# Normed queries rotated first and scaled by the root last, with the norm weights folded into the rotary tables

## The chip, the cores and the metric

The kernel runs on one core of a Trainium2 chip. The metric is device time in microseconds (us). Five engines work beside each other, each through its own list of instructions in order: TensorE (PE; its weight loads are shown as PEld), VectorE (DVE), ScalarE (ACT), GpSimd (POOL) and SyncE (SP, which issues transfers). They wait for each other through semaphores. In the views, L604 is line 604 of the kernel.

## The reference

One layer of a transformer for 1024 latent tokens (the `x` rows) and 256 context tokens, width 1024, all in float32. What matters here is the projection and what is done to the queries of the second head group:

```python
def rmsnorm(x, g):
    xf = x.astype(jnp.float32)
    y = xf * lax.rsqrt(jnp.mean(xf * xf, axis=-1, keepdims=True) + EPS)
    return (y * g.astype(jnp.float32)).astype(x.dtype)

def rope_rotate(x, ang):            # q = half of x's last axis; cos, sin of ang
    a, b = x[..., :q], x[..., q:]
    return jnp.concatenate([a * cos - b * sin, a * sin + b * cos], axis=-1)

p = h @ w_in                        # dq, dk, dv, gq, gk, gv are slices of p
gq = rmsnorm(gq.reshape(b, L, 8, 64), q_g)
gk = rmsnorm(gk.reshape(b, L, 2, 64), k_g)
dq, dk = rope_2d(dq, ang_row, ang_col), rope_2d(dk, ang_row, ang_col)
gq, gk = rope_2d(gq, ang_row, ang_col), rope_2d(gk, ang_row, ang_col)
```

`rope_2d` rotates the first 32 entries of a head by the token's row and the last 32 by its column. After this come two kinds of attention, an output projection with a norm, and a mixture of 64 experts of which each token takes 8, plus a shared one.

## The kernel before

The kernel has three stages on the same engines: `front` (modulation, norms, projection, rotation; to about 345 us), `attention` (to about 805 us) and `tail` (output projection, router, experts; to the end).

In `front` the projection is cut into five chunks of columns, in the order of `CH`: 8 key heads (c = 0), the 2 normed key heads with their values (c = 1), the 8 normed query heads (c = 2), 8 plain query heads (c = 3), values (c = 4). Each chunk is worked on for one tile of 128 tokens after the other. A pair of chunk and token tile is a unit; there are 46, and 20 to 27 are the normed queries, 28 to 35 the plain ones. The order is written out by hand: each engine runs a loop over the same iteration number n, and what stands in its list at n is:

- TensorE: `products(n)`, 24 matmuls of 512 columns for a normed query unit (for each of 8 slices k of the weights, three products of high and low parts), then `t_qk(n-2)`, four transposes of a rotated unit, and in some iterations matmuls for the modulation (`psM`, `psB`). The first unit of a chunk waits at each k for the low part of that slice (`s_wl`, L785).
- ScalarE: `out_chunk(n)` copies the product out of PSUM into one of two `qk_rows` buffers (it waits for the rotation two units back), then `turned_high(n-2)`. At n = 24 and n = 27 it makes the high parts of the next chunk's weights (`w_high`).
- VectorE: at n = 24 and n = 27 the low parts of the next chunk's weights (`w_low`, L580); then `head_squares(n)` (squares and sum per head, L604 and L605), `turned_low(n-2)` (L594), `rotary(n)`, and in every fourth iteration a bias add (L575) from whose result TensorE spreads a modulation row (L847).
- GpSimd: for each normed unit an add and a power, which give the root `hss[:, n % 2, 1]` (L280, L283).
- SyncE: issues the stores of the turned tiles and the loads of weight slices. There are four raw buffers, so the load of slice m waits for the low part of slice m - 4 (L324). The loads for k = 6 and 7 of chunk 3 stand at n = 27.

In `rotary` the normed units first multiply by the root and then by the norm's weights, both in place:

```python
dve.wait_ge(s_rr, n_normed(n) + 1)
step(nc.vector.tensor_tensor(X, X, hss[:, n % 2, 1, 0:nh].unsqueeze(2).broadcast_to([P, nh, HD]), ALU.mult))
step(nc.vector.tensor_tensor(X, X, gain[:, int(kind == "kv")].unsqueeze(1).broadcast_to([P, nh, HD]), ALU.mult))
```

Then come the cosine multiply (L627), four sine multiplies of swapped quarters (L633) and the add (L635), which signals `s_rope`. `step` makes the next VectorE instruction wait until its own has written. `vv` ("values") holds the token rows until they are transposed, and later the values.

Of the kernel before, what the change touches and what calls it, by code (L numbers as in the profile page):

```python
# [19 lines left out]
P = 128  # L20
# [86 lines left out]
def front(b, st, block, a, ident, rows, nlam, mhalf, vv, first, s_q, s_k, q_d, k_d, scores):  # L107
# [71 lines left out]
    with ExitStack() as ph:  # L179
# [86 lines left out]
        def n_turned(n):  # L266
            return sum(1 for m in turned if m < n)

        def n_normed(n):
            return sum(1 for m in normed if m < n)  # L270
# [269 lines left out]
        def _(dve):  # L540
# [57 lines left out]
            def head_squares(n):  # L598
# [5 lines left out]
                step(nc.vector.scalar_tensor_tensor(J, X, 1.0 / HD, X, ALU.mult, ALU.mult))  # L604
                nc.vector.tensor_reduce(hss[:, n % 2, 0, 0:nh], J, AX.X, ALU.add).then_inc(s_hv, 1)  # L605

            def rotary(n):
                c, t = units[n]
                kind = CH[c][2]
                nh = heads[kind]  # L610
                dve.wait_ge(s_che, n + 1)
                if n == 0:
                    dve.wait_ge(s_rt, 48)
                else:
                    dve.wait_ge(s_rope, n_turned(n))
                X = qk[:, n % 2, 0:nh * HD].rearrange("p (h d) -> p h d", d=HD)
                if n in normed:
                    dve.wait_ge(s_rr, n_normed(n) + 1)
                    step(nc.vector.tensor_tensor(X, X, hss[:, n % 2, 1, 0:nh].unsqueeze(2).broadcast_to([P, nh, HD]), ALU.mult))
                    step(nc.vector.tensor_tensor(X, X, gain[:, int(kind == "kv")].unsqueeze(1).broadcast_to([P, nh, HD]), ALU.mult))  # L620
                if n_turned(n) >= 2:
                    dve.wait_ge(s_T, turn_no["qk", turned[n_turned(n) - 2]] + 1)
                Y = t1[:, n_turned(n) % 2, 0:nh * HD]
                if t < NC:
                    nc.vector.tensor_copy(Y, qk[:, n % 2, 0:nh * HD]).then_inc(s_rope, 1)
                    return
                nc.vector.tensor_tensor(Y.rearrange("p (h d) -> p h d", d=HD), X, rt[:, t - NC, 0:1, :].broadcast_to([P, nh, HD]), ALU.mult)  # L627
                X5 = qk[:, n % 2, 0:nh * HD].rearrange("p (h f s d) -> p f h s d", f=2, s=2, d=16)
                T5 = t2[:, 0:nh * HD].rearrange("p (h f s d) -> p f h s d", f=2, s=2, d=16)
                S5 = rt[:, t - NC, 1, :].rearrange("p (f s d) -> p f s d", f=2, s=2)  # L630
                for f in range(2):
                    for s_ in range(2):
                        ins = nc.vector.tensor_tensor(T5[:, f, :, s_], X5[:, f, :, 1 - s_], S5[:, f, s_:s_ + 1].broadcast_to([P, nh, 16]), ALU.mult)  # L633
                step(ins)
                nc.vector.tensor_tensor(Y, Y, t2[:, 0:nh * HD], ALU.add).then_inc(s_rope, 1)  # L635
# [46 lines left out]
            for n in range(TOGETHER, NU + LAG):  # L682
                if n < NU:
                    c, t = units[n]
                    if n == last_of[c] and c + 1 < len(CH):
                        for k in range(PRE, KD):
                            w_low(c + 1, k)
                    if n == first_of[c] + 4 and c + 1 < len(CH):
                        for k in range(PRE):
                            w_low(c + 1, k)  # L690
                    if n > TOGETHER:
                        for k in range(KD):
                            for _, g, j in turns_within(n, k):
                                h_low(g, j)
                    if n in normed:
                        head_squares(n)
                if n == 6:
                    turned_low(2)
                    rotary(4)
                    turned_low(3)  # L700
                    rotary(5)
                elif n == 7:
                    turned_low(4)
                    rotary(6)
                    turned_low(5)
                    rotary(7)
                else:
                    for m in turned_after(n):
                        turned_low(m)
                    if n < STEADY:  # L710
                        rotary(n - 2)
                    elif n < NU and n in turned:
                        rotary(n)
                if n in MODS and MODS[n] % 4 == 3:
                    mod_part(EARLY + MODS[n] // 4)
                if n in SPREADS and LATER[SPREADS[n]][0] != B2:
                    j = SPREADS[n]
                    r, half = LATER[j]
                    R = rows[:, r, half * MC:(half + 1) * MC]
                    dve.wait_ge(s_mt, EARLY + j + 1)  # L720
                    dve.wait_ge(s_gains, 48)
                    if r == A2:
                        nc.vector.scalar_tensor_tensor(R, psB[:], 1.0, R, ALU.add, ALU.mult).then_inc(s_row, 1)
                    else:
                        nc.vector.tensor_tensor(R, psB[:], R, ALU.mult).then_inc(s_row, 1)
# [1812 lines left out]
```

## Time and profile before

| | us |
|---|---|
| median of 3 runs | 1963.21 (1961.21 to 1963.92) |
| profiled execution, its own time | 1959.93 |
| span in its profile | 1958.1 |
| TensorE busy | 1840.1 (94%) |
| VectorE busy | 1263.5 (65%) |
| ScalarE busy | 1123.9 (57%) |
| GpSimd busy | 764.8 (39%) |

The span is from the first to the last instruction; the execution's own time is 1.83 us longer. Busy time of TensorE counts matmuls that overlap, so 94% says that it seldom stands still, not that it is at its peak. Shares over the whole span mix three stages with different limits, so the stage of the change has to be read by itself.

### The profile page before, as it was taken

Reading aid. Unit: us, or ns where it says so; the run is one execution under the profiler, and the core shown is the slowest. Engines: PE = TensorE matmul, PEld = TensorE weight load, DVE = VectorE, ACT = ScalarE, POOL = GpSimd, SP = SyncE. Lnnn points to the kernel's source line nnn. Section 1 sums busy time; section 2 is a strip of 40 time slices with the busy share of each in tenths; the row PEclk is TensorE's granted clock in tenths of the full one; section 3 lists DMA queues with packets and bytes.
Section 4 is the critical chain, followed back from the end, with each engine's and each line's share of the span. In section 5 each row is a group of like instructions: output and inputs, shape, how many; then the busy total and the mean of one; then the engine's idle time right before and its main releaser. Section 6 shows DMA issues by size and latency. Waiting matters only on the chain.

```text
span 1958.1 us, 42271 instructions
## 1 busy us (share of the span) xinstructions
PE 1840.1 (94%) x12504; PEld 977.4 (50%) x12505; DVE 1263.5 (65%) x2134; ACT 1123.9 (57%) x1544; POOL 764.8 (39%) x1115
## 2 busy tenths in 40 slices
PE   6899899998999999898988999999989999999995
PEld 3677677665666566675644333333333333333332
DVE  3567741556888655475454777777757777777766
ACT  3632222665666566422323777777767777777772
POOL 1112101210111110044453666666656666666652
PEclk9999999999999999998989999999999999999998
DMA  8365562524443131288436989799999999999975
GB/s 317 114 197 180 175 209 44 144 59 126 103 119 87 33 89 30 98 197 150 99 94 219 331 288 330 250 336 334 334 337 348 297 344 348 304 350 343 311 243 204
DMA packets 154071, 416.80 MB, mean 213 GB/s; under 512 B 22177, under 2 KB 77345, under 8 KB 129105
## 3 DMA queue, kind: packets, MB, share of 16 engines
q1 hardware_dynamic: 94466, 302.87, 44.2%
q0 software_dynamic: 49808, 95.89, 20.8%
q10 hardware_dynamic: 9712, 16.99, 2.7%
q8 instruction: 43, 0.70, 0.2%
q14 instruction: 42, 0.34, 0.1%
HBM read 351.50 MB, written 83.67 MB: 222 GB/s over the span
## 4 chain that ended last, share of the span: by engine, by line
PE 41%; DMA 11%; DVE 2%; issue 2%; SPq 1%; POOL 1%; ACT 1%; POOLq 0%; DVEq 0%; ACTq 0%
PE ps_rg L2339 19%; PE ps_d L2355 9%; DMA w_experts_gate_up<-in_w_exp_up 8%; PE ps_y L2248 3%; PE ps_y L2323 3%; PE ps_rg L2267 2%; DMA x_in<-in_tokens 1%; PE ps_d L2286 1%; PE ps_rg L2365 1%; SPq L1503 1%; PE ps_d L2248 1%; PE ps_rg L2258 0%; DMA e_token<-slot_scratch,e_slot_row 0%; DMA gathered<-h_scratch,e_gather_index 0%; PE ps_rg L2342 0%
## 5 line engine op out<-in xcount | busy, mean ns | idle before, releaser
L2339 PE MATMUL ps_rg<-weight_slabs,gatheredT 128*32 128x512 f32 x3456 | 511.2, 596 | 0.1
L2342 PE MATMUL ps_rg<-w_experts_gate_up,gatheredT 128*32 (+1 forms) x1152 | 510.2, 596 | 0.0
L2109 DVE COPY weight_slabs<-w_experts_gate_up 128x1024 f32 x576 | 378.9, 719 | 60.1 <-PE ps_rg L2339 40.9
L1849 ACT ACTIVATE weight_slabs<-w_experts_gate_up 128x1024 f32 x288 | 304.7, 1059 | 71.2 <-PE ps_rg L2339 51.6
L2339 PEld LDWEIGHTS ps_rg<-weight_slabs,gatheredT 128*32 128x32 f32 x3456 | 135.7, 110 | 312.7 <-issue 302.6
L1019 DVE TENSOR_REDUCE neg_max<-ps_scores 128x1 f32<-128x1280 f32 x128 | 190.1, 1489 | 143.2 <-PE ps_scores L1034 143.0
L2117 DVE COPY weight_slabs<-w_experts_down 128x1024 f32 x288 | 194.3, 716 | 124.8 <-PE ps_rg L2339 120.8
L2355 PE MATMUL ps_d<-weight_slabs,e_actT 128*32 128x512 f32 x1728 | 261.6, 595 | 2.2 <-ACT weight_slabs L1855 2.2
L2359 PE MATMUL ps_d<-w_experts_down,e_actT 128*32 x576 | 260.6, 595 | 0.0
L1855 ACT ACTIVATE weight_slabs<-w_experts_down 128x1024 f32 x144 | 152.3, 1058 | 49.4 <-PE ps_rg L2339 45.5
L1742 POOL DMA_INDIRECT y_scratch<-e_y,e_target_index x72 | 137.9, 1916 | 108.4 <-DMA y_scratch<-e_y,e_target_index 49.4
L1714 POOL COPY e_weight<-gathered 128x1 f32 (+3 forms) x288 | 144.5, 502 | 58.6 <-POOL e_weight L1714 57.9
L1014 ACT ACTIVATE probs<-ps_scores,neg_max 128x1280 f32<-128x1280 f32 x92 | 122.3, 1329 | 76.1 <-DVE neg_max L1019 76.0
L1253 PE MATMUL ps_scores<-ident,probs 128*128 128x128 f32 x920 | 138.0, 278 | 20.9 <-DVE probsT L1179 8.6
L2355 PEld LDWEIGHTS ps_d<-weight_slabs,e_actT 128*32 128x32 f32 x1728 | 71.3, 110 | 171.7 <-issue 169.0
L1132 ACT ACTIVATE probsT<-ps_scores 128x512 f32<-128x512 f32 x184 | 109.3, 595 | 74.7 <-PE ps_scores L1253 72.3
L1253 PEld LDWEIGHTS ps_scores<-ident,probs 128*128 128x128 f32 x920 | 102.4, 141 | 81.8 <-ACT probsT L1132 45.6
L789 PE MATMUL ps_chunk<-w_in_high,hT_high 128*128 128x512 f32 (+1 forms) x336 | 130.0, 387 | 8.8 <-DVE w_in_low L580 4.6
L789 PE MATMUL ps_chunk<-w_in_low,hT_high 128*128 128x512 f32 (+1 forms) x336 | 123.8, 369 | 0.0
L789 PE MATMUL ps_chunk<-w_in_high,hT_low 128*128 128x512 f32 (+1 forms) x336 | 123.8, 368 | 0.0
L2342 PEld LDWEIGHTS ps_rg<-w_experts_gate_up,gatheredT 128*32 128x32 f32 x1152 | 121.1, 110 | 0.5
L1701 POOL DMA_INDIRECT e_token<-slot_scratch,e_slot_row x76 | 88.8, 1168 | 67.1 <-POOL e_slot_row L1698 64.9
(352 smaller groups left out, 3181.9 us busy)
## 6 DMA issues: line engine op xcount, KB each, us to landing
w_experts_gate_up<-in_w_exp_gate SPq DMA_DIRECT2D x64, 1024.0 KB, 7.3
w_experts_gate_up<-in_w_exp_up SPq DMA_DIRECT2D x64, 1024.0 KB, 10.3
w_experts_down<-in_w_exp_down SPq DMA_DIRECT2D x64, 1024.0 KB, 10.7
w_mod_later<-in_w_mod ACTq DMA_DIRECT2D x32, 512.0 KB, 4.8
w_mod_first<-in_w_mod SPq DMA_DIRECT2D x4, 2048.0 KB, 18.2
w_in_raw<-in_w_in SPq DMA_DIRECT2D x32, 256.0 KB, 5.7
y_scratch<-in_k_zeros SPq DMA_DIRECT2D x16, 512.0 KB
k_high_low<-k_scratch POOLq DMA_DIRECT2D x8, 640.0 KB, 5.0
```

The lines of the kernel that those rows point to most:

```text
L789: last = nc.tensor.matmul(bank(n)[:, 0:w], H[:, k, tok], W[:, m % WR, 0:w], start=(k + i == 0), stop=(k == KD - 1 and i == 2))
L1019: nc.vector.tensor_reduce(nm[:, n % 4:n % 4 + 1], S[:, span(u, r)], AX.X, ALU.max, negate=True).then_inc(s_m, 1)
L1253: last = nc.tensor.transpose(pT(u, kt)[:, j * P:(j + 1) * P], probs(u, j)[:, kt * P:(kt + 1) * P], ident[:])
L1714: nc.gpsimd.tensor_copy(wt[u][rows_q], xg[u][rows_q, ds(((e >> (6 * q)) & 63) + D, 1)]).then_inc(X["weight"], 1)
L1849: act.activation(slab[:, (v + j) % SLABS, 0].rearrange("p (a m) -> p a m", a=2), gate_up_part(ring_gu, gate_up_slot(w), j), ACT.Copy).then ...
L1855: act.activation(slab[:, (v + s) % SLABS, 0], down_row(down_slot(w), s), ACT.Copy).then_inc(X["cA"], 1)
L2109: last = nc.vector.tensor_copy(slab[:, (v + j) % SLABS, q - 1].rearrange("p (a m) -> p a m", a=2), gate_up_part(ring_gu, gate_up_slot(w), j))
L2117: last = nc.vector.tensor_copy(slab[:, (v + s) % SLABS, q - 1], down_row(down_slot(w), s))
L2339: last = nc.tensor.matmul(psR[tile(q)], xT[m][:, k, tile(q)], W, start=(k == 0), stop=(k == KD - 1))
L2342: last = nc.tensor.matmul(psR[tile(0)], xT[m][:, k, tile(0)], gate_up_chunk(ring_gu, slot, k), start=(k == 0), stop=(k == KD - 1))
L2355: last = nc.tensor.matmul(psD[tile(q), h], aT_e[:, s, tile(q)], slab[:, (v + s) % SLABS, q - 1, cols], start=(s == 0), stop=(s == 1))
L2359: last = nc.tensor.matmul(psD[tile(0), h], aT_e[:, s, tile(0)], down_row(slot, s, h * 512, 512), start=(s == 0), stop=(s == 1))
```

## The change

The table of cosines and sines is multiplied by the norm's weights once, into a part of `vv` that is free by then; the sine table takes the weights of the partner entry. Normed query units then rotate the raw rows with these tables and multiply by the root at the end. The normed keys (c = 1) and the plain heads are as before.

```diff
+            tq = vv[:, 0:NT, 0:2 * HD].rearrange("p t (a d) -> p t a d", a=2)
+
+            def gain_tables():
+                dve.wait_ge(s_T, turn_no["h", 2, KD - 1] + 1)
+                g = gain[:, 0]
+                nc.vector.tensor_tensor(tq[:, :, 0], rt[:, :, 0], g.unsqueeze(1).broadcast_to([P, NT, HD]), ALU.mult)
+                G5 = g.rearrange("p (f s d) -> p f s d", f=2, s=2)
+                S5 = rt[:, :, 1].rearrange("p t (f s d) -> p t f s d", f=2, s=2)
+                Q5 = tq[:, :, 1].rearrange("p t (f s d) -> p t f s d", f=2, s=2)
+                for f in range(2):
+                    for s_ in range(2):
+                        ins = nc.vector.tensor_tensor(Q5[:, :, f, s_], S5[:, :, f, s_],
+                                                      G5[:, f, 1 - s_].unsqueeze(1).broadcast_to([P, NT, 16]), ALU.mult)
+                step(ins)
+
+            def rotary_normed(n):
+                t, nh = units[n][1] - NC, heads["q"]
+                X = qk[:, n % 2].rearrange("p (h d) -> p h d", d=HD)
+                Y = t1[:, n_turned(n) % 2]
+                Yh = Y.rearrange("p (h d) -> p h d", d=HD)
+                dve.wait_ge(s_hv, n_normed(n) + 1)
+                dve.wait_ge(s_T, turn_no["qk", turned[n_turned(n) - 2]] + 1)
+                nc.vector.tensor_tensor(Yh, X, tq[:, t, 0:1].broadcast_to([P, nh, HD]), ALU.mult)
+                X5 = qk[:, n % 2].rearrange("p (h f s d) -> p f h s d", f=2, s=2, d=16)
+                T5 = t2[:].rearrange("p (h f s d) -> p f h s d", f=2, s=2, d=16)
+                S5 = tq[:, t, 1].rearrange("p (f s d) -> p f s d", f=2, s=2)
+                for f in range(2):
+                    for s_ in range(2):
+                        ins = nc.vector.tensor_tensor(T5[:, f, :, s_], X5[:, f, :, 1 - s_], S5[:, f, s_:s_ + 1].broadcast_to([P, nh, 16]), ALU.mult)
+                step(ins)
+                step(nc.vector.tensor_tensor(Y, Y, t2[:], ALU.add))
+                dve.wait_ge(s_rr, n_normed(n) + 1)
+                nc.vector.tensor_tensor(Yh, Yh, hss[:, n % 2, 1, 0:nh].unsqueeze(2).broadcast_to([P, nh, HD]), ALU.mult).then_inc(s_rope, 1)
+
             def rotary(n):
...
                 X = qk[:, n % 2, 0:nh * HD].rearrange("p (h d) -> p h d", d=HD)
+                if kind == "q" and n in normed:
+                    rotary_normed(n)
+                    return
                 if n in normed:
...
                         rotary(n - 2)
                     elif n < NU and n in turned:
                         rotary(n)
+                if n == first_of[2] - 1:
+                    gain_tables()
                 if n in MODS and MODS[n] % 4 == 3:
                     mod_part(EARLY + MODS[n] // 4)
```

## Rows read from the trace of the kernel before

**Rows 1.** The chain that ended last: shares of the span by engine, then by line.

```profile
PE 41%; DMA 11%; DVE 2%; issue 2%; SPq 1%; POOL 1%; ACT 1%; POOLq 0%; DVEq 0%; ACTq 0%
PE ps_rg L2339 19%; PE ps_d L2355 9%; DMA w_experts_gate_up<-in_w_exp_up 8%; PE ps_y L2248 3%; PE ps_y L2323 3%; PE ps_rg L2267 2%; DMA x_in<-in_tokens 1%; PE ps_d L2286 1%; PE ps_rg L2365 1%; SPq L1503 1%; PE ps_d L2248 1%; PE ps_rg L2258 0%; DMA e_token<-slot_scratch,e_slot_row 0%; DMA gathered<-h_scratch,e_gather_index 0%; PE ps_rg L2342 0%
```

**Rows 2.** Stretch: length, busy PE, PEld, DVE, ACT, POOL; PEclk, DMA share, GB/s.

```profile
221.00:225.00 4.00, 4.00 (x12) 3.12 (x12) 2.41 (x5) 1.67 (x4) 0.00 (x0) 0.63 0.42 131
225.00:345.00 120.00, 119.00 (x564) 91.19 (x563) 48.75 (x95) 29.47 (x51) 12.18 (x20) 1.00 0.53 152
```

**Rows 3.** TensorE timeline, 191 to 262 us: start, length, instruction [idle before it, releaser].

```profile
205.48 0.63 PE L754 MATMUL ps_turn<-ident,rope_a 128*128 128x128 f32 x4 [0.27 <-DVE rope_a L635]
212.81 0.63 PE L754 MATMUL ps_turn<-ident,rope_a 128*128 128x128 f32 x4 [1.24 <-DVE rope_a L635]
220.64 0.79 PE L789 MATMUL ps_chunk<-w_in_high,hT_high 128*128 128x512 f32 x1 [4.63 <-DVE w_in_low L580]
```

**Rows 4.** TensorE timeline right behind the last of these waits.

```profile
...
224.31 0.39 PE L789 MATMUL ps_chunk<-w_in_high,hT_high 128*128 128x512 f32 x1
...
226.15 0.39 PE L789 MATMUL ps_chunk<-w_in_low,hT_high 128*128 128x512 f32 x1
```

**Rows 5.** VectorE timeline of one normed query unit.

```profile
181.86 0.69 DVE L604 SCALAR_TENSOR_TENSOR rope_b<-qk_rows 128x512 f32<-128x512 f32 x1
...
183.19 0.68 DVE L594 SCALAR_TENSOR_TENSOR turned_low<-ps_turn,turned_high 128x512 fp32r<-128x512 f32 x1
185.40 0.69 DVE L619 TENSOR_TENSOR qk_rows<-qk_rows,head_squares 128x512 f32<-128x512 f32 x1 [1.53 <-POOL head_squares L283]
...
186.85 0.69 DVE L627 TENSOR_TENSOR rope_a<-qk_rows,rope_table 128x512 f32<-128x512 f32 x1
187.46 0.89 DVE L633 TENSOR_TENSOR rope_b<-qk_rows,rope_table 128x128 f32<-128x128 f32 x4
188.38 0.69 DVE L635 TENSOR_TENSOR rope_a<-rope_a,rope_b 128x512 f32<-128x512 f32 x1
189.18 0.69 DVE L604 SCALAR_TENSOR_TENSOR rope_b<-qk_rows 128x512 f32<-128x512 f32 x1
```

**Rows 6.** GpSimd timeline: the power for that unit.

```profile
183.63 1.64 POOL L283 TENSOR_TENSOR head_squares<-head_squares,minus_half_eps 128x8 f32<-128x8 f32 x1
```

**Rows 7.** Timeline at iterations 19 to 21: bias add and the spread that uses it.

```profile
166.62 0.68 DVE L575 TENSOR_TENSOR h_exact<-ps_mod,b_mod_rows 128x512 f32<-128x512 f32 x1
...
170.66 1.02 PE L847 MATMUL ps_spread<-h_exact,part_spread 128*128 128x512 f32 x2
```

**Rows 8.** ScalarE timeline: copy of one normed query chunk.

```profile
191.38 0.60 ACT L462 ACTIVATE qk_rows<-ps_chunk 128x512 f32<-128x512 f32 x1 [3.44 <-PE ps_chunk L789]
```

**Rows 9.** Timelines of VectorE, SyncE and ScalarE around the long wait.

```profile
219.90 2.49 DVE L580 TENSOR_TENSOR w_in_low<-w_in_raw,w_in_high 128x512 fp32r<-128x512 f32 x4
...
220.61 0.95 SPq L325 DMA_DIRECT2D w_in_raw<-in_w_in  x2
...
223.31 1.28 ACT L420 ACTIVATE w_in_high<-w_in_raw 128x512 fp32r<-128x512 f32 x2 [13.74 <-DMA w_in_raw<-in_w_in]
...
223.97 1.34 DVE L580 TENSOR_TENSOR w_in_low<-w_in_raw,w_in_high 128x512 fp32r<-128x512 f32 x2 [1.59 <-ACT w_in_high L420]
```

**Rows 10.** Timeline of GpSimd and VectorE early in the front, both busy.

```profile
46.97 0.56 POOL L283 TENSOR_TENSOR sum_squares<-sum_squares,minus_half_eps 128x1 f32<-128x1 f32 x1
47.08 1.28 DVE L580 TENSOR_TENSOR w_in_low<-w_in_raw,w_in_high 128x512 fp32r<-128x512 f32 x2
...
50.30 1.29 DVE L580 TENSOR_TENSOR w_in_low<-w_in_raw,w_in_high 128x512 fp32r<-128x512 f32 x2
...
51.12 0.88 POOL L283 TENSOR_TENSOR sum_squares<-sum_squares,minus_half_eps 128x1 f32<-128x1 f32 x1
```

**Rows 11.** Landing times of one tile's (w_in_raw) loads: 150 to 235 us, whole span.

```profile
DMA to landing us min/median/max: 2.7/3.4/6.5
...
DMA to landing us min/median/max: 2.4/4.6/12.4
```

## The prediction

> **What bounds the kernel now.** I read the chain of waits first. TensorE has its largest share, but the chain adds up to only 59% of the span [rows 1]. It is followed back from the end and does not reach the stage that the change edits, so it says nothing of that stage. Next I took the busy time by stretch: from 225 to 345 us TensorE works 119.0 of 120 us [rows 2]. Whatever makes TensorE late before 225 us is carried through the whole of that stretch, and the stages behind it start from what it finishes.
>
> So the question is whether TensorE waits while the normed query units (20 to 27) are worked on. Its timeline has three waits there: 0.27 us and 1.24 us for the rotated rows of VectorE, and 4.63 us for a low part of the weights [rows 3]. That low part too is VectorE's. In program order it stands at iteration 27, behind the rotation of unit 26, so VectorE is late by its backlog and not by the weights. After the long wait TensorE runs at the lower of its two levels: the granted clock from 221 to 225 us is 0.63 [rows 2]. From 220.64 to 224.31 us nine matmuls start, 3.67 us; the eight from 224.31 to 226.15 take 1.84 us, 0.23 each [rows 3, 4]. Nine at 0.23 would be 2.07, so the low clock costs 1.60 us. An idle time in the timeline counts from the end of a matmul of 0.39 us [rows 4], but the next could have started after 0.23, so each of the three waits is 0.16 longer than it says. In all TensorE loses 0.43 + 1.40 + 4.79 + 1.60 = 8.22 us here.
>
> The cause is VectorE's pitch. A normed unit goes from 181.86 to 189.18 us, 7.32 [rows 5]: 1.33 for squares and sum, 2.21 from the low-part instruction to the multiply by the root, 1.45 for that multiply and the gain multiply, 0.61 for the cosine, 0.92 for four sine multiplies, 0.80 for the add and the wait behind it. Of the 2.21 it idles 1.53 for the root that GpSimd makes [rows 5]. TensorE's two transposes of rows 3 stand 7.33 apart, VectorE's pitch; without the wait of 1.40 TensorE would have needed 5.93 for that unit. VectorE is the slower of the two, and its backlog grows from unit to unit.
>
> **The change, part by part.**
> Removed: one gain multiply of 128x512 in each of eight units, half of 1.45, that is 0.72 each [rows 5]. The other multiplies are the same instructions with other operands.
>
> Moved: the multiply by the root goes to the end. The idle 1.53 is filled, if the root is there when the add is done. The new unit is 1.33 (squares, sum) + 0.68 (low part: 2.21 less 1.53) + 0.61 (cosine) + 0.92 (sines) + 0.72 (add, which the next waits for, as the root's multiply does now) + 0.80 (root multiply and the wait behind it) = 5.06 us. The last multiply would start 4.26 after the unit's start, at 186.12 in the unit of rows 5; the root is done at 183.63 + 1.64 = 185.27 [rows 6]. That leaves 0.85, and in units 20 and 21, whose low parts are of narrow key units, some 0.4 less. The wait is hidden behind the cosine, sines and add. GpSimd's own two instructions do not move against the sum. The two waits written into the new function ask for things already done: the sum, and the transposes of the unit two earlier, which TensorE runs right behind the chunk.
>
> Added: the gain tables, once, at the end of iteration 19: one multiply of 512 and four of 128 elements in each partition. By the cosine and sine steps they take 0.61 + 0.92 = 1.53 us [rows 5]. The least they can take is that, since nothing overlaps them; from above I allow 3, as their strided tile has no row. Behind them on VectorE stand the bias add (L575), which starts at 166.62 and ends at 167.30, and unit 20. The spread matmul that needs it starts at 170.66, held by nothing [rows 7], so 1.53 fits into 3.36. Unit 20 starts 1.53 late, at 168.75, and the saving of 2.26 per unit has made that good after one unit. Their waits are for transposes long past.
>
> With 5.06 a unit VectorE has caught up with TensorE by unit 22 or 23, and is then paced by the chunk copies of ScalarE (0.60 each [rows 8]). I follow it to the place of the long wait. TensorE ends unit 26's chunk at 205.21 (205.48 less 0.27 [rows 3]). Copy until 205.9, VectorE from 206.0, rotated by 206.0 + 4.26 + 0.69 = 210.95. The low parts start when the rotation ends, and the one that TensorE asks for is done about 0.7 later, at 211.7 (now the load that waits for it is issued 0.71 after 219.90 [rows 9]). TensorE comes there at 216.01 - 0.16 - 0.43 - 1.40 = 214.0. No wait, so no low clock.
>
> What is late next: the weight slices for k = 6 and 7 of the same chunk. Their loads are issued only when the low part of k = 2 is done (220.61 now), land so that ScalarE starts on them at 223.31, and VectorE follows at 223.97 [rows 9]. The same steps from 211.7 put the low part of k = 6 at 211.7 + 2.7 + 0.66 + 0.7 = 215.8. TensorE comes to k = 6 at 214.0 + 12 x 0.23 = 216.8. It fits by 1.0 us. ScalarE holds unit 27's copy behind these slices, as it does now, and unit 27's transposes come a whole unit later.
>
> The sum: 8.22 us saved, nothing paid on the path. The profiled execution took 1959.93 us, so 1951.7 for it. The median of the runs is 1963.21, 3.3 above it; the same saving gives 1955.0.
>
> **Where the root could come late.** Now GpSimd's power runs while VectorE idles; after the change it runs beside multiplies with both inputs in SBUF. Such pairs stand early in the trace. A power that takes 0.56 us took 0.88 when it came at 51.12 into two such VectorE instructions (from 50.30, 1.29 for the two): GpSimd is held. The other way round, the power at 46.97 was running when a VectorE pair started at 47.08, and that pair took 1.28, no longer than the pair from 50.30 [rows 10]. So VectorE is not held by a power under way. Here the power starts at 183.63, within the low-part instruction (183.19 to 183.87), whose one input is PSUM, so it has begun before the cosine multiply.
> The Trainium skill ("SBUF — State Buffer", section "Who interferes with whom") says that a VectorE instruction with two SBUF inputs and a GpSimd instruction that reads SBUF exclude each other, and that the one issued first keeps the port for its whole length. The trace agrees for GpSimd behind VectorE (0.88 for 0.56) and not for VectorE behind a power (1.28 and 1.29). By that rule the first rival below would be the result.
>
> **Rivals.**
> First, *nothing is hidden*: the power holds the cosine multiply back until it ends, or is itself kept out until the add. Then only the gain multiply goes, and a unit takes 7.32 - 0.72 = 6.60. Seven units (20 to 26) gain 5.04, less 1.53 for the tables: VectorE starts the low parts at 219.90 - 3.5 = 216.4, the one in question is done at 217.1, TensorE has come at 214.0. A wait of 3.1 and the low clock (1.6) remain of 8.22: 3.5 saved, 1959.7. For it: the 0.88. Against: the 1.28.
> Second, *the 8 us are absorbed later*: some later wait ends at the same time as before and grows by what came early; 1963.2. For it: the chain does not tie this stage to the end, and 8% of it is waits for expert weights [rows 1]. Against: those transfers, like the loads of attention, are issued behind semaphores of the work itself, so they move with it, and TensorE has no slack to 345 us.
> Third, *slower: the slices for k = 6 come late*. The 1.0 us hold only for a landing in 2.7 us. Between 150 and 235 us landings of this tile took 2.7 to 6.5, over the whole front up to 12.4 [rows 11]. At 12.4 the slice is 9.7 later than reckoned, TensorE waits 8.7 and pays 1.6 for the clock: 10.3 lost against 8.2 gained, 1965.3. It decides from a landing of about 10.3 us on. For it: that maximum. Against: the queue is nearly idle there, and the slice took 2.7 in the same place now. At 6.5 the cost would be 2.8 and the clock, a saving of about 4.
> That the change does not do what it says would show as a multiply by the root still ahead of the cosine; the program order excludes it.
>
> **How the numbers follow.** Forecast as worked out 0.68, nothing hidden 0.15, absorbed 0.11, late slices 0.06. The time is 1955.0. Its own range is 1952.5 to 1957.5: the runs spread by 2.7 us, the tables may cost more, and the waits may not go to the last tenth. The range to 8 in 10 runs from 1952 up to 1960.5, into the first rival. A difference under 0.2% (3.9 us) cannot be told from none here. Faster: 0.68 and about half of the first rival with some late slices, 0.77; same 0.17; slower 0.06.
>
> **What would show it.** VectorE: units 22 to 26 some 5 us from squares to the last multiply, idle until ScalarE's copy and not until GpSimd; no idle time ahead of the root multiply. TensorE: none of the three waits of rows 3, granted clock 1.00 from 205 to 225 us, and unit 28's end near 218 instead of 226. The end of the front, the start of attention and the end of the program all about 8 us earlier. I am wrong if VectorE waits for GpSimd ahead of the last multiply or its cosine multiply grows to 2 us (first rival), if TensorE waits at k = 6 (third), or if 225 to 345 moves by 8 us and the end does not (second).

## The result, and the profile after

| | before | changed |
|---|---|---|
| median of 6 runs each | 1962.97 us (1961.21 to 1965.87) | 1950.36 us (1945.61 to 1955.56) |
| profiled execution, its own time | 1959.93 us | 1950.90 us |
| span in its profile | 1958.1 us | 1949.1 us |

The ratio is 0.9937, interval 0.9917 to 0.9957: the change made the kernel faster. By the medians it saved 12.6 us where 8.2 were forecast, and 1950.36 lies 1.6 us below the low end of the forecast range (1952.0). The two profiled executions differ by 9.0 us.

The stretch of the change, by busy time (length, busy PE, PEld, DVE, ACT, POOL, PEclk, DMA share, GB/s), in the changed kernel:

```profile
205.00:221.00 16.00, 16.00 (x81) 12.42 (x80) 12.59 (x26) 6.95 (x12) 3.67 (x4) 1.00 0.60 192
221.00:225.00 4.00, 4.00 (x20) 3.27 (x19) 3.93 (x9) 0.01 (x1) 0.00 (x0) 1.00 0.48 141
225.00:345.00 120.00, 118.80 (x572) 89.48 (x570) 43.72 (x79) 32.47 (x54) 11.48 (x20) 1.00 0.48 138
```

TensorE has no idle time from 205 to 225 us, and its granted clock from 221 to 225 is 1.00, the level of 2.4 GHz, where it was 0.63 [rows 2]. Its timeline in the changed kernel, at the four transposes of each of units 23 to 27 and at slices k = 2 and k = 6 of unit 28, which come between units 25 and 26:

```profile
197.92 0.60 PE L793 MATMUL ps_turn<-ident,rope_a 128*128 128x128 f32 x4
...
205.87 0.60 PE L793 MATMUL ps_turn<-ident,rope_a 128*128 128x128 f32 x4
...
211.78 0.60 PE L793 MATMUL ps_turn<-ident,rope_a 128*128 128x128 f32 x4
...
214.78 0.39 PE L828 MATMUL ps_chunk<-w_in_high,hT_high 128*128 128x512 f32 x1
...
217.50 0.39 PE L828 MATMUL ps_chunk<-w_in_high,hT_high 128*128 128x512 f32 x1
...
218.86 0.60 PE L793 MATMUL ps_turn<-ident,rope_a 128*128 128x128 f32 x4
...
224.80 0.60 PE L793 MATMUL ps_turn<-ident,rope_a 128*128 128x128 f32 x4
```

No line has a bracket: all three waits of [rows 3] are gone. From unit 24's transposes to unit 27's TensorE takes 18.9 us (205.87 to 224.80); before it took 27.1 (205.48 to 232.59). That is 8.2 us, but it is not what the forecast sum of 8.22 adds up: this stretch starts behind the first of the three waits (0.43), and it ends behind a fourth, which the prediction did not count. In the kernel before, unit 23's transposes, the last product ahead of unit 27's transposes, and these:

```profile
197.12 0.60 PE L754 MATMUL ps_turn<-ident,rope_a 128*128 128x128 f32 x4
...
232.08 0.39 PE L789 MATMUL ps_chunk<-w_in_low,hT_high 128*128 128x512 f32 x1
232.59 0.63 PE L754 MATMUL ps_turn<-ident,rope_a 128*128 128x128 f32 x4
```

TensorE stands idle there from 232.47 to 232.59, 0.12 us (too short for a bracket), or 0.28 by the prediction's way of counting. From unit 23's transposes to unit 27's, a stretch that holds all four waits, it took 35.5 us before (197.12 to 232.59) and takes 26.9 now (197.92 to 224.80): 8.6 us saved. All profiles with the front of the kernel before have 35.0 to 35.6 there, all with that of the changed kernel 26.9. That the shorter stretch gives just the forecast figure is chance.

VectorE's timeline in the changed kernel: the tables at the end of iteration 19, the bias add behind them, unit 20's start, cosine multiply and last multiply, the start of unit 21, then unit 23 from its squares to its last multiply:

```profile
167.39 0.68 DVE L612 TENSOR_TENSOR values<-rope_table,head_gains 128x512 f32<-128x512 f32 x1
167.99 0.89 DVE L618 TENSOR_TENSOR values<-rope_table,head_gains 128x128 f32<-128x128 f32 x4
168.91 0.69 DVE L575 TENSOR_TENSOR h_exact<-ps_mod,b_mod_rows 128x512 f32<-128x512 f32 x1
169.52 0.68 DVE L604 SCALAR_TENSOR_TENSOR rope_b<-qk_rows 128x512 f32<-128x512 f32 x1
...
171.12 0.69 DVE L629 TENSOR_TENSOR rope_a<-qk_rows,values 128x512 f32<-128x512 f32 x1
...
173.41 0.69 DVE L639 TENSOR_TENSOR rope_a<-rope_a,head_squares 128x512 f32<-128x512 f32 x1
174.21 0.69 DVE L604 SCALAR_TENSOR_TENSOR rope_b<-qk_rows 128x512 f32<-128x512 f32 x1
...
185.73 0.69 DVE L604 SCALAR_TENSOR_TENSOR rope_b<-qk_rows 128x512 f32<-128x512 f32 x1 [1.04 <-ACT qk_rows L462]
...
187.66 0.68 DVE L629 TENSOR_TENSOR rope_a<-qk_rows,values 128x512 f32<-128x512 f32 x1
188.26 0.89 DVE L635 TENSOR_TENSOR rope_b<-qk_rows,values 128x128 f32<-128x128 f32 x4
189.18 0.69 DVE L637 TENSOR_TENSOR rope_a<-rope_a,rope_b 128x512 f32<-128x512 f32 x1
189.91 0.69 DVE L639 TENSOR_TENSOR rope_a<-rope_a,head_squares 128x512 f32<-128x512 f32 x1
```

The tables cost 1.52 us (167.39 to 168.91). Unit 20 takes 4.69 us to the start of unit 21. In unit 23 the last multiply starts 4.18 after the squares, with no wait ahead of it, and the unit itself had to wait 1.04 for ScalarE's copy: VectorE is no longer the slower of the two. GpSimd's powers for units 20 and 23 of the changed kernel:

```profile
171.28 2.03 POOL L283 TENSOR_TENSOR head_squares<-head_squares,minus_half_eps 128x8 f32<-128x8 f32 x1
...
187.50 1.64 POOL L283 TENSOR_TENSOR head_squares<-head_squares,minus_half_eps 128x8 f32<-128x8 f32 x1
```

The power for unit 23 is done at 189.14, 0.77 before the last multiply starts. It runs beside the cosine and sine multiplies, which take 0.68 and 0.89 as they did with GpSimd idle (0.69 and 0.89 [rows 5]). The power for unit 20 starts 0.16 behind a cosine multiply (171.12) and takes 2.03 instead of 1.64; it is done at 173.31, only 0.10 before that unit's last multiply (173.41).

At the chunk boundary the changed kernel's VectorE, SyncE, ScalarE and VectorE again (answering to [rows 9]):

```profile
211.49 2.49 DVE L580 TENSOR_TENSOR w_in_low<-w_in_raw,w_in_high 128x512 fp32r<-128x512 f32 x4
...
212.20 0.95 SPq L325 DMA_DIRECT2D w_in_raw<-in_w_in  x2
...
214.82 1.31 ACT L420 ACTIVATE w_in_high<-w_in_raw 128x512 fp32r<-128x512 f32 x2 [4.87 <-DMA w_in_raw<-in_w_in]
...
215.48 1.38 DVE L580 TENSOR_TENSOR w_in_low<-w_in_raw,w_in_high 128x512 fp32r<-128x512 f32 x2 [1.50 <-ACT w_in_high L420]
```

The slice for k = 6 landed 2.6 us after its issue (212.20 to 214.82). Its low part was done at about 216.2 (half of 1.38 behind 215.48), and TensorE came to it at 217.50: 1.3 us to spare.

Where the 8 us are later shows in the starts of stages in the profiles (us; each is the first TensorE instruction of its kind):

| profile of | unit 24 to unit 27 transposes | attention's first transposes of `probs` | third stage | experts' first rows | experts to the end |
|---|---|---|---|---|---|
| before | 27.1 | 357.0 | 805.8 | 1054.1 | 904.0 |
| changed | 18.9 | 349.0 | 798.3 | 1045.0 | 904.1 |

Attention starts 8.0 earlier, the third stage 7.5, the experts 9.1, and the end comes 9.0 earlier. The start of the third stage repeats well: 805.8 to 807.7 in the four whole-kernel profiles of the kernel before (two of them with memsets added, see below), 797.3 to 799.3 in the four of the changed kernel (one with memsets).

### The profile page after: what moved, and what is told of

Read it like the earlier page. It is cut to its first block, busy times and chain, and to the rows that moved or that the text cites. A ratio compares the mean times of both kernels' runs of the same rounds, so it can differ in the third digit from the quotient of the medians.

```text
span 1949.1 us, 42277 instructions
## 1 busy us (share of the span) xinstructions
PE 1835.1 (94%) x12504; PEld 973.0 (50%) x12505; DVE 1259.0 (65%) x2131; ACT 1124.6 (58%) x1544; POOL 756.8 (39%) x1115
## 4 chain that ended last, share of the span: by engine, by line
PE 43%; DMA 9%; DVE 3%; issue 2%; SPq 1%; ACT 1%; POOL 0%; DVEq 0%; ACTq 0%; POOLq 0%
PE ps_rg L2378 21%; PE ps_d L2394 10%; DMA w_experts_gate_up<-in_w_exp_up 6%; PE ps_y L2362 3%; PE ps_y L2287 2%; PE ps_rg L2306 2%; DMA x_in<-in_tokens 1%; PE ps_d L2325 1%; PE ps_d L2287 1%; PE ps_rg L2404 1%; SPq L1542 1%; DMA gathered<-h_scratch,e_gather_index 0%; DMA e_token<-slot_scratch,e_slot_row 0%; PE ps_rg L2297 0%; PE ps_rg L2381 0%
## 5 line engine op out<-in xcount | busy, mean ns | idle before, releaser
L1781 POOL DMA_INDIRECT y_scratch<-e_y,e_target_index x72 | 131.8, 1831 | 115.8 <-DMA y_scratch<-e_y,e_target_index 57.7
L1753 POOL COPY e_weight<-gathered 128x1 f32 (+3 forms) x288 | 149.6, 519 | 58.2 <-POOL e_weight L1753 58.0
L1740 POOL DMA_INDIRECT e_token<-slot_scratch,e_slot_row x76 | 93.3, 1228 | 67.1 <-POOL e_slot_row L1737 64.9
```

What stands on the lines that cost most here:

```text
L1753: nc.gpsimd.tensor_copy(wt[u][rows_q], xg[u][rows_q, ds(((e >> (6 * q)) & 63) + D, 1)]).then_inc(X["weight"], 1)
```

## The experiments

Two questions were open. Is it the order (root last) or the folding (tables) that gives the 8 us, and by the mechanism forecast? And why do the medians show 12.6 us where the stretch shows 8.2: a second effect, or scatter? The theory: the order fills VectorE's wait, TensorE's three waits and the low clock go, and 8 us are carried to the end. The rivals: the tables matter too; the 8 us don't reach the end and something else made the kernel faster; any edit moves the third stage.

**Both kernels again, unaltered.** No edit.

> The kernel before, unaltered, timed against itself: what two sets of runs of one program differ by. Theory 'carried': the change saves 8.2 to 8.7 us in the front and nothing else, and the 12.6 us between the medians holds some 4 us of scatter; then two sets of the kernel before may differ by 2 to 4 us (0.1 to 0.2%) too, and its runs may spread over more than the 4.7 us seen so far. Rival 'more behind the front': the change also shortens something after 225 us by some 4 us; then the two sets agree within 1 us.

Measured: 1967.20 us (1957.96 to 1975.30, 12 runs) against 1965.64 (1956.70 to 1976.41, 29 runs) for the runs of the same kernel beside it; ratio 1.0004 (0.9986 to 1.0023).

> The changed kernel, unaltered, in more runs and with a second profile. 'Carried': ratio to the kernel before 0.9958 (8.2 us) to 0.9955, between 0.995 and 0.997; in the profile unit 28 ends 8 us earlier than before and the end is earlier by the same within 1.5 us. 'More behind the front': ratio 0.9935 again (12.6 us), and a stretch behind 225 us in which the offset to the kernel before grows by 3 us or more.

Measured: 1956.33 us (1951.50 to 1961.77, 12 runs), ratio 0.9959 (0.994 to 0.9977): 9.3 us by the medians.

> The changed kernel again, for more runs. 'Carried': ratio 0.9958 within its interval (8.2 us); with the runs so far some 24 in all, whose median lies 8 to 10 us under that of the kernel before. 'More behind the front': 0.9935 (12.6 us).

Measured: 1955.27 us (1948.01 to 1961.84, 8 runs) against 1966.55 (1956.82 to 1972.13, 19 runs); ratio 0.9943 (0.9918 to 0.9967): 11.3 us.

One program, unaltered, is spread over more than 17 us. The first six runs of the kernel before were 4.7 us from end to end; no run shows a reason for that, and it is taken for chance. Busy time by stretch, before and behind the experts' first rows, for the kernel before:

```profile
0.00:1054.00 1054.00, 967.26 (x4816) 664.47 (x4817) 626.06 (x1180) 477.38 (x811) 208.73 (x305) 0.98 0.48 127
1054.00:1958.00 904.00, 872.85 (x7688) 312.90 (x7688) 637.44 (x954) 646.47 (x734) 556.05 (x811) 0.98 0.92 313
```

and for the same program in its second profile:

```profile
0.00:1055.00 1055.00, 968.08 (x4816) 665.25 (x4817) 625.74 (x1180) 477.38 (x810) 209.20 (x304) 0.98 0.48 127
1055.00:1972.00 917.00, 876.61 (x7689) 316.97 (x7688) 638.38 (x954) 647.36 (x734) 557.73 (x811) 0.98 0.91 308
```

Up to the experts the two executions are within 1.5 us of each other; behind them one needs 13 us more for the same instructions (7689 matmuls for 7688 by the edge of the stretch). TensorE is idle there for 40.4 us (917.00 less 876.61) where it was 31.2. The transfer engines are busy for 0.92 and 0.91 of that stretch. In this pair the scatter is the experts'. Over the profiles of all whole kernels the experts take 899.4 to 916.7 us, and the part of the third stage ahead of them 246.1 to 253.5. So the scatter is the third stage's, and most of it the experts'. The chain that ended last in the longer of the two executions above, shares of the span by engine:

```profile
DMA 19%; PE 17%; issue 9%; POOL 8%; DVE 3%; POOLq 2%; SPq 1%; ACT 1%; DVEq 0%; ACTq 0%
```

Of the span 19% is transfers and 17% TensorE, where the shorter one had 11% and 41% [rows 1]. Why the transfers come later in one execution than in another was not settled.

**The third stage left out.** The same edit in both kernels:

```diff
-            tail(b, a, ident, rows, sg, ...)
+            with nc.Block() as block:          # one transfer of attention's result to out
...
+                    sp.dma_start(out[0], o_d).then_inc(s_end, 16)
```

> The kernel before without its third stage (output projection, router and experts are left out; the attention result is copied to the output). Theory 'scatter of the expert stage': what is left repeats within 1 or 2 us from run to run, where the whole kernel spreads over 20. If the spread of the whole kernel came from the front, attention or the launch, it would still be here.

> The changed kernel without its third stage, as the other one. 'Carried': its median is 8.2 us (7.5 to 8.7) under the median of the kernel before without that stage, clear of both spreads. 'More behind the front' as far as attention goes: 10 us or more.

Measured: 825.33 us (824.63 to 827.30) and 817.47 us (817.05 to 820.78), 5 runs each: 7.9 us. Without the stage that scatters, the change shows about what its stretch shows, through all of attention. Runs are within 4 us here, on less than half the length.

**The order alone.** No tables; the gain multiply stays in each unit, and the root is multiplied in last:

```diff
-                nc.vector.tensor_tensor(Yh, X, tq[:, t, 0:1].broadcast_to([P, nh, HD]), ALU.mult)
+                step(nc.vector.tensor_tensor(X, X, gain[:, 0].unsqueeze(1).broadcast_to([P, nh, HD]), ALU.mult))
+                nc.vector.tensor_tensor(Yh, X, rt[:, t, 0:1].broadcast_to([P, nh, HD]), ALU.mult)
...
-                if n == first_of[2] - 1:
-                    gain_tables()
```

> Only the order is changed: rows are multiplied by the norm weights in every unit as before, rotated with the plain tables, and multiplied by the root last; no gain tables. By the sum of the prediction a unit takes 5.06 + 0.72 = 5.78 us on VectorE, still under TensorE's 5.93, so all three waits go and 8 us are saved (ratio 0.996), though the slices for k = 6 then come about when TensorE does (0 to 1 us of wait). Rival 'the saved multiply is what counts': without the folding the gain falls to about the half or less (ratio 0.998).

Measured: 1952.82 us (1949.96 to 1958.82, 6 runs), ratio 0.9949 (0.9931 to 0.9967); unit 24's to unit 27's transposes 18.9 us. Its VectorE, one unit:

```profile
180.64 0.69 DVE L604 SCALAR_TENSOR_TENSOR rope_b<-qk_rows 128x512 f32<-128x512 f32 x1 [1.18 <-ACT qk_rows L462]
...
182.57 0.68 DVE L629 TENSOR_TENSOR qk_rows<-qk_rows,head_gains 128x512 f32<-128x512 f32 x1
...
185.55 0.69 DVE L640 TENSOR_TENSOR rope_a<-rope_a,head_squares 128x512 f32<-128x512 f32 x1
186.58 0.69 DVE L604 SCALAR_TENSOR_TENSOR rope_b<-qk_rows 128x512 f32<-128x512 f32 x1 [0.34 <-ACT qk_rows L462]
```

The unit is 0.73 longer (4.91 from squares to last multiply, for 4.18), and VectorE still waits for ScalarE and not the other way round. TensorE has no wait from 163 to 235 us.

> The order alone (root last, norm weights multiplied per unit, no tables), again, beside the changed kernel on the same chip. The front's timeline makes them equal, 27.1 against 18.9 us in the stretch for both, so both should save 8.2 us and differ by less than the scatter (2 to 3 us between medians). If the folding counts by itself, the changed kernel is faster by 2 us or more.

Measured: 1955.52 us (1946.37 to 1968.60, 12 runs), ratio 0.9957 (0.9938 to 0.9976). All 18 runs of it have the median 1954.59, the 26 of the changed kernel 1955.40: no difference can be told.

**The tables alone.** Tables as in the change, but the root multiplied in first:

```diff
+                dve.wait_ge(s_rr, n_normed(n) + 1)
+                step(nc.vector.tensor_tensor(X, X, hss[:, n % 2, 1, 0:nh].unsqueeze(2).broadcast_to([P, nh, HD]), ALU.mult))
                 nc.vector.tensor_tensor(Yh, X, tq[:, t, 0:1].broadcast_to([P, nh, HD]), ALU.mult)
...
-                step(nc.vector.tensor_tensor(Y, Y, t2[:], ALU.add))
-                dve.wait_ge(s_rr, n_normed(n) + 1)
-                nc.vector.tensor_tensor(Yh, Yh, hss[:, n % 2, 1, 0:nh].unsqueeze(2).broadcast_to([P, nh, HD]), ALU.mult).then_inc(s_rope, 1)
+                nc.vector.tensor_tensor(Y, Y, t2[:], ALU.add).then_inc(s_rope, 1)
```

> Only the folding: tables as in the change, but the multiply by the root stands first, so VectorE waits for GpSimd. By the sum of the prediction a unit takes 7.32 - 0.72 = 6.60 us, TensorE keeps a wait of about 3 us for the low part of the weights in unit 28 with the low clock behind it, and 3.5 us are saved (ratio 0.998). Rival 'the saved multiply is what counts': 6 us or more are saved (ratio 0.997 or lower) and the wait of 4.63 us is gone.

Measured: 1961.71 us (1955.07 to 1970.34, 12 runs), ratio 0.9988 (0.9971 to 1.0006); unit 24's to unit 27's transposes 23.8 us, so 3.3 saved in the stretch. Its VectorE:

```profile
183.54 0.69 DVE L604 SCALAR_TENSOR_TENSOR rope_b<-qk_rows 128x512 f32<-128x512 f32 x1
...
187.08 0.69 DVE L630 TENSOR_TENSOR qk_rows<-qk_rows,head_squares 128x512 f32<-128x512 f32 x1 [1.53 <-POOL head_squares L283]
...
190.14 0.69 DVE L604 SCALAR_TENSOR_TENSOR rope_b<-qk_rows 128x512 f32<-128x512 f32 x1
```

its TensorE:

```profile
218.70 0.50 PE L828 MATMUL ps_chunk<-w_in_high,hT_high 128*128 128x512 f32 x1 [2.98 <-DVE w_in_low L580]
```

and its window behind that wait:

```profile
219.00:223.00 4.00, 4.00 (x12) 2.94 (x11) 2.34 (x5) 1.54 (x3) 0.00 (x0) 0.60 0.42 131
```

This kernel waits for the root as the first rival would, and the rival's price was right: a pitch of 6.60 (forecast 6.60), a wait of 2.98 (3.1), the lower clock behind it (0.60 over these 4 us), 3.3 us saved (3.5). Folding the weights in is worth 3.3 us in the stretch when it stands alone, and nothing there on top of the order. The whole runs of this kernel do not tell it from the kernel before (the interval holds 1).

**The root made late.** GpSimd's power for the normed queries is run twice, in the changed kernel and in the one before; only the second is used:

```diff
             def rstd(dst, src, w, done):
+                if w == 8:
+                    nc.gpsimd.tensor_tensor(dst, src, mhalf[:, 0:w], ALU.pow).then_inc(s_pool, 1)
+                    n[0] += 1
+                    pool.wait_ge(s_pool, n[0])
```

> The changed kernel with the power that makes the root run twice for query units, so that the root comes about 1.7 us later. Theory 'the wait is hidden': the root then ends about 5.1 us after the unit's start, the last multiply would stand at 4.2, so VectorE waits about 0.9 ahead of it; a unit takes about 6.0 us, near TensorE's 5.93, and the stretch from unit 24's transposes to unit 27's (27.1 us before, 18.9 changed) stays within 0.5 us of 18.9. Rival 'VectorE is held by the power': the cosine multiply stretches or starts later by 1.6 us or more and the stretch grows by 2 us or more.

> The kernel before with the same doubled power. There the root is waited for in the open: each unit takes 7.32 + 1.7 = 9.0 us, and the front from 165 us to unit 27's transposes grows by about 7 x 1.7 = 12 us. If the wait did not set the pitch, it would grow by much less.

Measured, one run each: 1969.86 and 1984.09 us beside 1966.39 for the kernel before (13 runs). Single runs of this kernel tell little, so the profiles decide. In the kernel before with the doubled power, VectorE:

```profile
185.89 0.69 DVE L608 SCALAR_TENSOR_TENSOR rope_b<-qk_rows 128x512 f32<-128x512 f32 x1
...
191.14 0.69 DVE L623 TENSOR_TENSOR qk_rows<-qk_rows,head_squares 128x512 f32<-128x512 f32 x1 [3.24 <-POOL head_squares L287]
...
194.92 0.69 DVE L608 SCALAR_TENSOR_TENSOR rope_b<-qk_rows 128x512 f32<-128x512 f32 x1
```

The wait grows from 1.53 to 3.24, by one power, the pitch from 7.32 to 9.03, and unit 27's transposes come 14.5 us later (247.1 for 232.6, where about 12 were expected): the pitch of VectorE sets TensorE's time here, as the prediction read it. In the changed kernel with the doubled power, GpSimd:

```profile
185.36 1.64 POOL L281 TENSOR_TENSOR head_squares<-head_squares,minus_half_eps 128x8 f32<-128x8 f32 x1 [2.39 <-DVE head_squares L609]
187.07 0.27 POOL L284 TENSOR_TENSOR head_squares<-head_squares,minus_half_eps 128x8 f32<-128x8 f32 x1
187.42 2.08 POOL L287 TENSOR_TENSOR head_squares<-head_squares,minus_half_eps 128x8 f32<-128x8 f32 x1
```

and VectorE:

```profile
183.87 0.69 DVE L608 SCALAR_TENSOR_TENSOR rope_b<-qk_rows 128x512 f32<-128x512 f32 x1
...
185.79 0.68 DVE L633 TENSOR_TENSOR rope_a<-qk_rows,values 128x512 f32<-128x512 f32 x1
186.39 0.89 DVE L639 TENSOR_TENSOR rope_b<-qk_rows,values 128x128 f32<-128x128 f32 x4
187.32 0.69 DVE L641 TENSOR_TENSOR rope_a<-rope_a,rope_b 128x512 f32<-128x512 f32 x1
189.61 0.69 DVE L643 TENSOR_TENSOR rope_a<-rope_a,head_squares 128x512 f32<-128x512 f32 x1 [1.60 <-POOL head_squares L287]
190.41 0.69 DVE L608 SCALAR_TENSOR_TENSOR rope_b<-qk_rows 128x512 f32<-128x512 f32 x1
```

The expectation that the stretch would hardly move missed: 23.3 us, not 18.9. The second power started 0.10 behind VectorE's add (187.32) and took 2.08, and the root was done at 189.50, 1.49 behind the add's end (188.01). VectorE waited 1.60 and its pitch was 6.54, near the first rival's 6.60. So the cover behind the root is real but short: in the change as it stands it is 0.77 us in unit 23 and 0.10 in units 20 and 21.

**The change, with its 8 us given back.** Ahead of unit 28 TensorE runs 36 matmuls into a buffer that is free by then, which do not enter the result. The two waits in front of them are for things already done (the low part of that unit's first slice, and the reads of the buffer), so the 36 are the whole delay:

```diff
             for n in range(TOGETHER, NU + LAG):
+                if n == first_of[3]:
+                    pe.wait_ge(s_wl, 3 * KD + 1)
+                    pe.wait_ge(s_row, 4)
+                    for _ in range(36):
+                        nc.tensor.matmul(psB[:], hH[:, 0, 0:P], wH[:, 4], start=True, stop=True)
```

> The changed kernel with 36 extra matmuls (8.2 us) on TensorE ahead of unit 28's products, which do not enter the result. 'Carried': everything behind starts where it does in the kernel before, within 0.7 us at the start of attention and of the output projection, and the time is the kernel before's (ratio 0.999 to 1.001). 'More behind the front': the time stays about 4 us under the kernel before (ratio 0.998).

Measured: 1962.95 us (1959.45 to 1970.89, 10 runs), ratio 0.9987 (0.9968 to 1.0006). Its TensorE:

```profile
213.06 8.45 PE L872 MATMUL ps_spread<-w_in_high,hT_high 128*128 128x512 f32 x36
...
232.73 0.60 PE L793 MATMUL ps_turn<-ident,rope_a 128*128 128x128 f32 x4
```

Unit 27's transposes are back at 232.7 (before: 232.6), attention's of `probs` at 356.9 (357.0), the third stage at 806.2 (805.8), and the time is nearly back too.

> The changed kernel with 8.2 us of extra matmuls in the front, in more runs. 'Scatter': ratio 1.000 now (0.998 to 1.002), so the 0.9987 of the first set was chance. 'Saved behind the front by the changed program': 0.9985 again.

Measured: 1965.34 us (1958.64 to 1970.88, 12 runs), ratio 0.9993 (0.9972 to 1.0014). With all the rest of the change in place but the 8 us given back, the 22 runs of both sets lie 0.7 us under the kernel before by the median (resampled, from 1.3 above to 3.9 under), so most of the gain is gone: the 8 us in front are its cause, and no later wait absorbs them. One thing blurs the remainder: these runs take 2.7 us longer than their spans (median), those of the kernel before 1.8. By the spans alone the held kernel is 1.6 us under (1962.5 for 1964.1), so a rest of an us or two is not excluded.

**Programs with a few more instructions.** Three, or sixteen, memsets of a small tile at the start of VectorE's list, in the kernel before and in the changed one:

```diff
             step(nc.vector.memset(psM[:], 0.0))
+            for _ in range(3):
+                step(nc.vector.memset(lamt[:], 0.0))
```

> The kernel before with three tiny VectorE instructions added at its very start, where VectorE waits for a load anyway: a program that differs from the kernel before in nothing that costs time. 'Carried, and the rest is scatter': ratio 1.000, between 0.998 and 1.002. Rival 'the expert stage depends on the program': any edit of VectorE's list moves the third stage by 2 to 3 us, so this kernel is under the kernel before too (ratio 0.9985) although nothing was saved.

> The same with sixteen such instructions. 'Scatter': ratio 1.000 (0.998 to 1.002). 'Depends on the program': off from 1 by 0.1% or more, up or down, and not by the same amount as with three.

> The changed kernel with the three instructions, which gives it as many VectorE instructions as the kernel before. 'Scatter': ratio 0.9958 within its interval, like the changed kernel. 'Depends on the program': another value than the changed kernel's, off by 2 to 3 us.

Measured: before with three 1966.82 us (12 runs), ratio 1.0004 (0.9983 to 1.0025); with sixteen 1967.00 (12 runs), 0.9998 (0.9975 to 1.002); changed with three 1956.68 (11 runs), 0.9951 (0.9929 to 0.9972), 8.7 us below the 1965.36 of the 34 runs of before beside them. Together the 24 runs of before with memsets lie 1.3 us above the kernel before (resampled, from 1.1 under to 3.1 above). The 2 to 3 us under it that the rival wants are not there.

**All whole runs together.** The kernel before has 113 runs with the median 1965.64 (standard deviation 4.5), the changed one 26 with 1955.40 (4.4). The difference is 10.2 us; resampled medians put it at 8.4 to 13.3. The 8.6 of the front (8.1 to 8.7) lie at the edge of that. Whether another 1 or 2 us come from the expert stage starting earlier stays open: the runs neither show them nor exclude them.

## Why the prediction was right and where it was wrong

**The bound (right).** The wait of TensorE was VectorE's backlog. Making VectorE's pitch longer by one power (7.32 to 9.03) moved TensorE by 14.5 us; making it shorter took all of TensorE's waits away.

**The parts (most right within a few tenths).** Tables 1.52 for 1.53. The last multiply 4.18 behind the squares for 4.26. Unit 20 4.69, for 5.06 less some 0.4 for the narrow low part. VectorE waited for ScalarE from unit 22 on (forecast 22 or 23). Root done 0.77 ahead of its use for 0.85 in unit 23. In units 20 and 21, where some 0.45 was left by the forecast, it was done only 0.10 ahead: the prediction let every power begin before the cosine multiply, and in these two it began 0.15 to 0.16 behind it and took 2.03. Low part of k = 6 done 1.3 us before TensorE for 1.0. All clock times at the boundary came 0.5 to 0.8 later than forecast (k = 2 at 214.78 for 214.0), since this execution was already later ahead of it: unit 24's transposes at 205.87, for the 205.21 that I had worked out. Other profiles of the same changed kernel have them at 204.9 and 206.9, so that is the front's own scatter, and no step of the change.

**The sum (right but for one small wait).** 8.22 forecast; 8.6 measured from unit 23's transposes to unit 27's (8.1 to 8.7 over the profiles), 8.0 at attention's start, 7.9 without the third stage. The fourth wait (0.28) was not in the sum, which with it is 8.50.

**The first rival (excluded here, rightly priced).** VectorE never waited for GpSimd in units 20 to 27. With the root first, or with a doubled power, the pitch became 6.60 and 6.54 and the saving in the stretch from unit 24's transposes 3.3 and 3.8. The Trainium skill ("SBUF — State Buffer", sections "SBUF: two separate sides" and "Who interferes with whom") says that VectorE instructions with two SBUF inputs and GpSimd's reads of SBUF exclude each other and that the first holds the port for all of its length. The trace agrees with that for GpSimd behind VectorE (2.03 and 2.08 for 1.64), and not for VectorE behind a power under way (cosine 0.68 and sines 0.89, unchanged, beside the power from 187.50). The prediction had chosen the trace's side from [rows 10], and that choice held.

**The second rival (excluded).** The stretch given back gave nearly all of the time back, and the kernels without the third stage carried 7.9 us to their end.

**The third rival (did not happen).** The slice landed in 2.6 us; it would have had to take about 3.9 before TensorE waited at all.

**The step that failed: "How the numbers follow".** "Its own range is 1952.5 to 1957.5: the runs spread by 2.7 us" took three runs for the scatter of the kernel, and so did "a difference under 0.2% (3.9 us) cannot be told". One unaltered program is spread over 1956.7 to 1980.1 with a standard deviation of 4.5. By an estimate from that (1.25 times 4.5 over the root of the count), the median of three such runs is off by some 3.2 us and that of six by some 2.3, where the own range left 2.5 to each side and the wider one 3.0 below. Both medians that the forecast and its miss rest on were low beside all runs: the start, 1963.21, by 2.4 (1965.64), and the result, 1950.36, by 5.0 (1955.40), more than twice the 2.3 and with no run that shows a reason. The result lies 4.6 under the forecast 1955.0: 5.0 for its own low draw and 2.0 for the saving over all runs (10.2 for 8.2), less 2.4 for the low start. Scatter is thus the larger part of the miss; of the 2.0, some 0.4 is shown in the front (8.6 for 8.2), and whether the rest is more than scatter stays open. The profile before hints at the scatter in only one place: the transfer engines are busy for 0.92 of the expert stage, and TensorE stands idle there for 31 us, which were 40 in another execution. That 1955.40 is near the forecast 1955.0 is luck, since the start was 2.4 us too low and the saving over all runs 2.0 larger.

## What to carry to other kernels

A wait on a slow helper engine is worth moving behind independent work before an operation is removed: in the stretch of 8.2 us here the order alone gave all of the gain, the folding alone 3.3. Ask which of two engines has the longer pitch in the stage, and stop when the other one paces it; the shorter unit beyond that point bought nothing that could be told. And before a range is given, time one program in many runs: three that agree did not tell how far it scatters (here most in the stage whose transfers are busy for nine tenths of the time), and an effect of some tenths of a per cent is better timed in a kernel cut down to the stages that repeat.

## What the runs showed of the hardware

A power of 1.64 us on GpSimd under way did not slow VectorE's multiplies beside it, but a power that started 0.10 to 0.16 behind one of them took 2.03 to 2.08. And the expert stage of one program took 904.0 us in one execution and 916.7 in another with the same instructions, while the 1054 us ahead of it repeated within 1.5 in these two. In another program, with three memsets more, that stage began 7.1 us later (1061.2 for 1054.1) and took 904.0.
